# Decay sums of all heads transposed once per layer, broadcast per head by fp32r products

### What is the reference?

```python
g = -jnp.exp(a_log) * jax.nn.softplus(a_in.reshape(B, T, 2, DN_HEADS) + dt_bias)   # log decay per token, direction, head
...
gc = jnp.cumsum(chunks(g), axis=-1)
diff = gc[..., :, None] - gc[..., None, :]
decay = jnp.where(incl, jnp.exp(jnp.where(incl, diff, 0.0)), 0.0)
a_mat = jnp.where(strict, jnp.einsum('nbhik,nbhjk->nbhij', kb, kc) * decay, 0.0) + eye
t_inv = lax.linalg.triangular_solve(a_mat, eye, lower=True, unit_diagonal=True)
...
qk = jnp.einsum('nbhik,nbhjk->nbhij', qc, kc) * decay
```

### Which lines change?

Once per layer, behind the product of projection unit 6, TensorE transposes the 32 columns of `gcs` (two directions, two groups, eight heads) into PSUM. ScalarE rounds this to fp32r as the high rows, in its step 7, between the split of unit 7 and the evacuation of unit 5. VectorE subtracts them from PSUM to get the low rows, in its step 7, before the convolution of that step. In the head loop each of the four products of a head takes one column of a selection matrix, broadcast to 64 x 128, as the stationary matrix and the 64 x 128 high and low rows as the moving one, all in fp32r. The triangle of ones is no longer used there.

```diff
+        foldR = sb("foldR", [P, 32], F32R)
+        sums = sb("sums", [64, P], F32R)
...
+            oi.inc(AC(foldR[:, :], con[:, K_FOLD:K_FOLD + 32], ACT.Copy), "fold")
...
+                    if n == 7:
+                        act.wait_ge(gat_p.sem, gat_p.at("gT", l))
+                        oga.inc(AC(sums[0:32, :], ps[0:32, 1, 0:P], ACT.Copy), "gh")
                     m = n - 2
                     if 0 <= m < 12:
                         wait_used(act, up + m)
...
+                    if n == 6:
+                        pe.wait_ge(gat_v.sem, gat_v.at("gcs", l))
+                        oga.inc(tr(ps[0:32, 1, 0:P], gcs[:, 0:32]), "gT")
...
                             if i == 0:
-                                pe.wait_ge(gat_v.sem, gat_v.at("gcs", l))
+                                pe.wait_ge(gat_v.sem, gat_v.at("gl", l))
...
-                pe.wait_ge(gat_v.sem, gat_v.at("beta", l))
-                pe.wait_ge(init_a.sem, init_a.at("id"))
+                pe.wait_ge(gat_v.sem, gat_v.at("gl", l))
+                pe.wait_ge(init_a.sem, init_a.at("fold"))
...
                     for d, g, c in inst():
-                        ins = mm(ps[:, 4, c:c + P], GT[:, h, 0, d, g:g + 1].to_broadcast([P, P]), tri(d), start=False,
+                        q = 8 * (2 * d + g) + h
+                        ins = mm(ps[:, 4, c:c + P], foldR[0:64, q:q + 1].to_broadcast([64, P]), sums[:, :], start=False,
                                  stop=True, skip_group_check=True)
...
                     if n == 7:
                         decay_out()
+                        dve.wait_ge(gat_a.sem, gat_a.at("gh", l))
+                        oga.inc(TT(sums[32:64, :], ps[0:32, 1, 0:P], sums[0:32, :].bitcast(F32), ALU.subtract), "gl")
                     if n >= 3 and n % 2 and (n - 3) // 2 < 12:
                         conv((n - 3) // 2)
```

More of the change, by code:

```diff
@@ L309, in program @@
         s_st = sem("states_in")
-        init_a = steps("init_act", 1, ["cond", "sel", "id"])
+        init_a = steps("init_act", 1, ["cond", "sel", "id", "fold"])
         init_p = steps("init_pe", 1, ["condT"])
@@ L325, in program @@
         evac = steps("proj_evac", 1, ["b%d" % j for j in range(12)] + ["t%d" % j for j in range(9)])
-        gat_p = steps("gates_pe", 1, ["cw", "bp", "ba", "gc"])
+        gat_p = steps("gates_pe", 1, ["cw", "bp", "ba", "gc", "gT"])
         gat_v = steps("gates_dve", 1, ["cw", "bp", "ba", "a", "na", "e1", "sp", "g0", "gcol", "gcs", "kd",
-                                       "gc", "egc", "negc", "ekd", "b1", "rb", "beta"])
-        gat_a = steps("gates_act", 1, ["eb", "ea", "el", "ln", ("ex", 2)])
+                                       "gc", "egc", "negc", "ekd", "b1", "rb", "beta", "gl"])
+        gat_a = steps("gates_act", 1, ["eb", "ea", "el", "ln", ("ex", 2), "gh"])
         cnv_v = steps("conv_dve", QKV_CH // 2, ["t%d%d" % (j, s) for j in range(TAPS) for s in range(2)])
```

### Where does the old version spend its time?

How to read it: one execution, slowest core, us unless ns; L and a number is a source line. 1 busy time by engine, 2 the same in 40 slices (tenths; PEclk the granted TensorE clock), 3 DMA queues, 4 the chain that set the end, 5 groups by cost and what they waited for, 6 DMA issues and landing times.

```text
span 2382.9 us, 31105 instructions
## 1 busy us (share of the span) xinstructions
PE 2150.5 (90%) x11648; PEld 1783.9 (75%) x11648; DVE 1595.9 (67%) x1684; ACT 1197.8 (50%) x1300; POOL 183.3 (8%) x225
## 2 busy tenths in 40 slices
PE   5999897879997998997877999999899989999993
PEld 2988775668996987785656878777687878778782
DVE  3776454645445775554556878787787868788883
ACT  2543333533344543332534767666566656666671
POOL 2111223000000111322000000000000000000000
PEclk9999998989998999997888999999999999999997
DMA  8554363335553555232325989999898989989891
GB/s 292 174 168 162 132 200 132 116 102 164 179 177 124 163 173 173 95 128 84 128 85 199 365 308 347 325 327 327 307 346 311 345 288 354 324 324 350 319 372 42
DMA packets 254557, 537.97 MB, mean 226 GB/s; under 512 B 9541, under 2 KB 56709, under 8 KB 252357
## 3 DMA queue, kind: packets, MB, share of 16 engines
q1 hardware_dynamic: 250596, 526.11, 63.0%
q0 software_dynamic: 3808, 9.80, 1.2%
HBM read 532.21 MB, written 3.67 MB: 225 GB/s over the span
## 4 chain that ended last, share of the span: by engine, by line
PE 41%; issue 6%; DVE 3%; ACT 2%; DMA 1%; POOL 0%; DVEq 0%; ACTq 0%; POOLq 0%; SPq 0%
PE ps L1052 24%; PE ps L1055 12%; ACT wsp L427 2%; PE ps L1034 1%; DVE wsp L432 1%; PE ps L1470 1%; PE ps L1481 1%; DMA ring<-in_w_e_up 1%; DMA ring<-in_w_e_down 1%; PE ps L1256 0%; PE ps L1264 0%; PE ps L1266 0%; DVE tok L2067 0%; PE ps L1070 0%; PE ps L1064 0%
## 5 line engine op out<-in xcount | busy, mean ns | idle before, releaser
L432 DVE TENSOR_TENSOR wsp<-ring,wsp 128x2048 fp32r<-128x2048 f32 x453 | 1025.7, 2287 | 212.0 <-ACT wsp L427 210.7
L427 ACT ACTIVATE wsp<-ring 128x2048 fp32r<-128x2048 f32 x453 | 861.7, 1916 | 344.8 <-PE ps L1055 206.0
L1052 PE MATMUL ps<-wsp,hT 128*128 128x512 f32 (+1 forms) x3328 | 760.8, 378 | 45.5 <-ACT wsp L427 34.1
L1052 PEld LDWEIGHTS ps<-wsp,hT 128*128 128x128 f32 x3328 | 587.7, 193 | 161.8 <-ACT wsp L427 24.3
L1055 PE MATMUL ps<-wsp,hT 128*128 128x512 f32 (+1 forms) x1664 | 391.8, 369 | 1.0 <-DVE wsp L432 0.6
L1055 PEld LDWEIGHTS ps<-wsp,hT 128*128 128x128 f32 x1664 | 290.2, 189 | 57.6 <-DVE wsp L432 5.9
L1052 PE MATMUL ps<-wsp,fT 128*128 128x512 f32 x1072 | 272.8, 400 | 21.7 <-ACT wsp L427 20.3
L1052 PEld LDWEIGHTS ps<-wsp,fT 128*128 128x128 f32 x1072 | 205.6, 193 | 66.7 <-issue 13.9
L1055 PE MATMUL ps<-wsp,fT 128*128 128x512 f32 x536 | 142.8, 392 | 0.5 <-DVE wsp L432 0.5
L1125 PE MATMUL ps<-hT,wsp 128*128 128x256 f32 x1152 | 140.1, 284 | 0.2
L1780 DVE TENSOR_TENSOR dnx<-ps,dnx 128x512 f32<-128x512 f32 x96 | 66.2, 689 | 109.9 <-PE ps L1266 109.4
(11 more groups left out here) (285 smaller groups left out, 1861.6 us busy)
## 6 DMA issues: line engine op xcount, KB each, us to landing
ring<-in_w_e_gate SPq DMA_DIRECT2D x112, 1024.0 KB, 7.3
ring<-in_w_e_up SPq DMA_DIRECT2D x112, 1024.0 KB, 6.9
ring<-in_w_e_down SPq DMA_DIRECT2D x112, 1024.0 KB, 6.6
ring<-in_w_in SPq DMA_DIRECT2D x60, 1024.0 KB, 5.3
ring<-in_w_ada SPq DMA_DIRECT2D x48, 1024.0 KB, 5.4
ring<-in_w_ff_gate SPq DMA_DIRECT2D x11, 1024.0 KB, 5.3
ring<-in_w_ff_up SPq DMA_DIRECT2D x11, 1024.0 KB, 5.3
ring<-in_w_ff_down SPq DMA_DIRECT2D x11, 1024.0 KB, 5.6
```

The lines of the kernel that those rows point to most:

```text
L427: act.activation(part(u, 0), unit(u), ACT.Copy).then_inc(unit_hi, 1)
L432: dve.tensor_tensor(part(u, 1), unit(u), part(u, 0).bitcast(F32), ALU.subtract).then_inc(unit_lo, 1)
L1052: mm(o, (hi, lo)[x], part(u, 0)[:, c:c + wide], start=(first and x == 0), stop=False)
```

### How fast was the old version?

| what | value |
|---|---|
| profiled execution, span | 2382.9 us |
| measured median | 2384.24 us |
| TensorE products, busy | 2150.5 us, 90% of the span |
| TensorE weight loads, busy | 1783.9 us, 75% |
| VectorE busy | 1595.9 us, 67% |
| ScalarE busy | 1197.8 us, 50% |
| line 1208, products of `decay` | 128 records, 237.4 to 1053.1 us |
| granted clock, 80 to 93 us | 1.00 |
| granted clock, 275 to 372 us | 1.00 |
| granted clock, 950 to 975 us (a 5.42 us wait for a DMA of states within) | 0.86 |

### What was expected?

The prediction took TensorE to bound both places the change acts in. Minus 8.8 us (head loop), plus 10 (stall and transposes), plus 2 to 3 (clock) gave about 4 us more: 2388 us, range 2379 to 2397.

### What happened to the run time?

Run time went up by 0.66%.

The changed kernel takes 2400.65 us, the median of four runs (2398.11 to 2405.72), against 2385.06 us (2381.82 to 2387.41), the median of four, for the kernel before. The ratio is 1.0066, with a 95% interval of 1.0051 to 1.0082: it is slower by about 15.6 us. The profiled execution has a span of 2398.1 us, 15.2 more than that of before.

The account below looks back on a forecast made before the run.

Parts of the forecast that it names:

- The wait: Projection: ScalarE waits for the new transpose before evacuating unit 5; TensorE idles almost 5 us per layer, 9 to 10 us.
- the two transposes: Projection, behind unit 6: the added transposes themselves, put at 0.5 us on top of the stall.
- milder case: Projection: if VectorE's convolution is quicker there, the stall shrinks to 3 us and the time falls to 2380 us.
- The clock: TensorE's granted clock, lowered by the idle gap (0.86 in a window with a 5.4 us gap): plus 2 to 3 us.
- the gain in the head loop: Head loop: four fp32r products cost 0.33 instead of 0.88 us, 0.55 less for each of 16 heads and layers, 8.8 us.
- the way to the slower side: Head loop: 128-column fp32r products cost as much as fp32 ones, so only the stall is left, about 2396 us.

### Why the prediction failed

It forecast 2388 us, between 2379 and 2397, inside no change; measured were 2400.65.

**The main cause** is a wait that the change put into ScalarE's order. ScalarE must have the transposed sums, which TensorE makes behind projection unit 6, before it evacuates unit 5. That holds up SiLU, the convolution on VectorE that needs it, and the split of unit 8's weights, so TensorE idles for 4.64 us in each layer and resumes at half clock. With everything else of the change kept, ScalarE's copy made behind the evacuation of unit 6 and VectorE's subtraction two steps later, the kernel took 2389.29 us; with the wait kept and the old fp32 products put back, 2399.88. Units 4 to 9 take 7.2 and 7.4 us more in the two layers, 14.6 of the 15.2 us between the profiled executions.

**The wait was forecast rightly.** The prediction had unit 8 ready near 103.4 us, almost 5 us idle per layer and 9 to 10 in all. Measured: 103.80, and 9.8 us (twice 4.9 from the end of unit 7 to the start of unit 8). The 0.5 us that it gave the two transposes has no row behind it; they cost 0.02 to 0.1 us each. Its milder case, a stall of 3 us in each layer and 2380 us, adds up to about 2382 by its own terms; VectorE's convolution did not get quicker (5.32 us up to the split of unit 8, before and after).

**The clock was sized too small.** The prediction added 2 to 3 us for it. Units 8 and 9 took 13.82 us in layer 0 and 13.98 in layer 1 instead of 11.54, 4.7 us in all. The granted clock was 1.00 up to the gap and 0.82 on average over the two units behind it: it was 0.50 for their first 5 us, 1.2 instead of 2.4 GHz, and 1.00 at their end. Where TensorE was given products to run through the gap, it stayed at 1.00 and the two units took 11.58 us, so the gap is what lowers it.

The Trainium skill, "TensorE: Matmul & The Clock Gate", section "What's actually happening", says that the array runs at half rate by default and that activity releases it. The trace agrees: 0.82 behind the gap, 1.00 with the gap filled.

**The failed step is the gain in the head loop.** The prediction took 0.55 us off for each of 16 steps (8 heads, 2 layers), 8.8 us, by pricing a 128-column fp32r product near 0.08 us and leaving its neighbours as they were. The level with the decay products got only 0.12 us shorter, 5.33 to 5.21, or 1.9 us in all. The four products hold TensorE for 0.59 us instead of 0.88, but they use 64 rows of the array between products that use 128. The mask's product ahead of them holds the engine for 0.41 us instead of 0.32, and the first product behind them for 0.32 instead of 0.22. With the same products padded to 128 rows by zeros (and the wait gone), the four took 0.39 us, the level 4.88, 0.45 less than with fp32, and the kernel was 5.3 us faster than with 64 rows and the wait gone (2383.96 against 2389.29). So of the 0.43 us that each step fell short, 0.33 went with the height, and the other 0.10 was too low a price: four products of full height at 0.10 us each, not 0.08, and 0.06 more for the product behind them.

The trace shows where some of the 0.33 us lies: with 128 rows the first weight load of the four starts 0.23 us ahead of its product, under the mask's product, and with 64 rows only together with its product, behind some 0.26 us without a load at each of the 16 steps (4.2 us in all).

The Trainium skill, "TensorEngine Tiling (Array Packing)", section "Key Properties", says that a change of the tiling mode drains TensorE. The held-back weight load fits that; that a product of 64 rows counts as such a change, and that it is a drain, no run here shows.

So of the sum, minus 8.8 plus 10 plus 2 to 3, the first term was really minus 1.9 and the last plus 4.7. With the measured terms it is minus 1.9 plus 9.8 plus 4.7, or 12.6 us, and up to 0.2 for the two transposes. The prediction named as the way to the slower side that fp32r products are as dear as fp32 ones, at 2396 us; the loss of the gain was real, its reason another.

**What stays open.** About 3 us of the 15.6 lie outside these terms. With the wait gone, the kernel with 64-row products is still 4 us above the one before (1.0020, 1.0006 to 1.0034), though its projection is as quick and its head loop quicker. With old products and no wait it was 1.0008 (0.9998 to 1.0018). Set against what units 4 to 9, the head loop and the transposes give, the three kernels with fp32r products are 3 to 6 us too slow (the change, the wait gone, the wait gone with 128 rows), and the two with the old products 0 to 2 (with the wait and without). That points at the fp32r products, whatever their height, but each of these figures is known to 2.4 to 4 us, so it is not shown.

One piece of the difference between the profiled executions can be seen at the start of layer 1, where the gaps ahead are those of the kernel before and the same products run longer:

```profile
758.62 0.32 PE L1034 MATMUL ps<-con,cwr 120*128 120x120 f32 x1 [1.41 <-DVE hT L1552]
758.88 1.93 PE L1079 MATMUL ps<-hT,wba 128*32 128x256 f32 x32
```

```profile
767.45 0.46 PE L1040 MATMUL ps<-con,cwr 120*128 120x120 f32 x1 [1.41 <-DVE hT L1562]
767.84 3.51 PE L1085 MATMUL ps<-hT,wba 128*32 128x256 f32 x32
```

The first pair is the kernel before, the second the change: 1.93 against 3.51 us, at a granted clock of 1.00 against 0.53. These 32 products stand at the start of both layers, so the profiles of the seven kernels have them 14 times: eight times in 1.93 us, six times in 3.28 to 3.55. The long ones come with the wait and without it, with fp32r products and, with the wait gone, in both layers with the old fp32 ones. So 1.6 us here go with neither edit, and a profile has them or not.

### What carries over to other kernels?

On an engine that does its work in program order, a small new operation costs what stands behind it: put it where its input is already there, here behind the evacuation that waits for the same unit anyway. An idle gap on TensorE can be paid twice, here 4.9 us as time and 2.3 to 2.4 us in the clock after it; filling it with products that nobody reads saved the second part but not the kernel's time. A product that uses fewer rows of the array than its neighbours can lose its gain at the two borders; padding with zeros to the same height gave it back in the step here, though the whole kernel with padding and without the wait was no clearly faster than before (0.9992, 0.9978 to 1.0005).

### What was not expected of the hardware?

- Four fp32r products of 128 columns held TensorE for 0.59 us at a height of 64 rows between 128-row products, and for 0.39 us at 128 rows. The fp32 ones took 0.88.
- The change of height, there and back, cost 0.33 us per step, more than was left of the gain (0.11 us) by fp32r.
- A gap of 4.64 us was followed by 2.3 to 2.4 us of lost time in the next two units; with the gap filled by products whose result nobody reads the loss was gone.
- Behind nearly the same gaps at the start of a layer, the same 32 products took 1.93 us in eight cases and 3.28 to 3.55 us in six, with no edit that goes with it.
